# A decoder step on one core: page numbers in registers, compression weights outside the weight ring, and small TensorE work in another order

### What is the reference?

```python
h, gate_ada = ada_norm(x, c, norm_g, w_ada, b_ada)       # mod = silu(c) @ w_ada + b_ada
f, nsa_rows, win_rows, dsa_rows, idx_rows = in_projection(h, w_in, pos)
nsa_all = jnp.concatenate([gather_pages(cache_nsa, page_table), nsa_rows], axis=1)

def compress(rows, pe, w1, w2):                           # once for keys, once for values
    blk = rows[:, blk_idx] + pe[None, None, :, None, :]   # blocks of 32 rows, stride 16
    flat = jnp.swapaxes(blk, 2, 3).reshape(Bx, n_cmp, G, CMP_BLOCK * HEAD_DIM)
    return jax.nn.silu(flat @ w1) @ w2

dots = jnp.einsum('bthd,bsd->bths', idx_q, idx_k).astype(jnp.float32) * (IDX_DIM ** -0.5)
score = jnp.einsum('bths,bth->bts', jax.nn.relu(dots), idx_w.astype(jnp.float32)) * (IDX_HEADS ** -0.5)
_, sel = lax.top_k(score, topk)                           # DSA: 128 of 512 keys, 65 of 260
```

### Which lines change?

Each page number is loaded into a register of SyncE once and used again. The two loads of compression weights (`cmpw`) leave the two-buffer ring for buffer 7, which is the memory of the DSA query heads; the first of them waits until the indexer's sample products, which used that memory, are done, and the other loads take the ring's buffers in alternation without them. In slots 3 and 4 of the small work the raw blocks come earlier, with head transposes or mask expansions after every second one; the hidden layer and the modulation follow, and the remaining heads stand between them and what reads them. Mask expansion moves from slot 5 to slot 4. The selection rounds run ahead of the copy of one head pair in place of ahead of the copies of `ck` and `cvp`.

```diff
@@ _plan_aux
-    queries(3, ROT, range(2))
-    for n in range(4):
-        add(3, "raw", (0, n), "av"[n % 2])
+    def raws(at, which, between):
+        for n in range(4):
+            add(at, "raw", (which, n), "av"[n % 2])
+            if n % 2:
+                add(at, *between[n // 2])
+
+    raws(3, 0, [("q", (ROT, 0), "a"), ("q", (ROT, 1), "v")])
+    add(3, "hid", 0, "a")
+    add(3, "mod", (4, 1), "a")
     queries(3, ROT, range(2, 4))
-    for kind, n, e in (("qs", ROT, "v"), ("hid", 0, "a"), ("mod", (4, 1), "a"), ("ck", 0, "v"), ("modT", (4, 1), "v")):
+    for kind, n, e in (("qs", ROT, "v"), ("ck", 0, "v"), ("modT", (4, 1), "v")):
         add(3, kind, n, e)
-    queries(4, DSAQ, range(2))
-    for n in range(4):
-        add(4, "raw", (1, n), "av"[n % 2])
-    queries(4, DSAQ, range(2, 4))
-    for kind, n, e in (("qs", DSAQ, "v"), ("hid", 1, "a"), ("mod", (5, 0), "a"), ("cvp", 0, "v"), ("cvs", 0, "a"),
-                       ("modT", (5, 0), "v")):
+    raws(4, 1, [("selx", 0, "a"), ("selx", 1, "a")])
+    add(4, "hid", 1, "a")
+    add(4, "mod", (5, 0), "a")
+    queries(4, DSAQ, range(4))
+    for kind, n, e in (("qs", DSAQ, "v"), ("cvp", 0, "v"), ("cvs", 0, "a"), ("modT", (5, 0), "v")):
         add(4, kind, n, e)
-    for kind, n, e in (("mod", (5, 1), "a"), ("selx", 0, "a"), ("selx", 1, "a"), ("modT", (5, 1), "v"),
-                       ("grow", 0, "v"), ("grow", 1, "v"), ("k", WIN, "a"), ("kn", WIN, "v")):
+    for kind, n, e in (("mod", (5, 1), "a"), ("grow", 0, "v"), ("grow", 1, "v"), ("modT", (5, 1), "v"),
+                       ("k", WIN, "a"), ("kn", WIN, "v")):
         add(5, kind, n, e)
@@ slot
+CMPW_SLOT = 7
-    return i % SLOTS
+    if LOADS[i][0] == "cmpw":
+        return CMPW_SLOT
+    return (i - sum(x[0] == "cmpw" for x in LOADS[:i])) % SLOTS
@@ SyncE
             def page(i):
-                return sp.value_load(pages[0:1, i:i + 1], min_val=0, max_val=a["cache_nsa_kv"].shape[1] - 1)
+                if i not in page_of:
+                    page_of[i] = sp.value_load(pages[0:1, i:i + 1], min_val=0, max_val=a["cache_nsa_kv"].shape[1] - 1)
+                return page_of[i]
...
                     elif old[0] == "cmpw":
                         sp.wait_ge(aux_done, AUX_AT[("hid", old[1])] + 1)
+                    elif kind == "cmpw":
+                        sp.wait_ge(aux_done, AUX_AT[("sdots", 0)] + 1)
@@ VectorE, aux
-                    if kind == "ck":
+                    if (kind, n) == ("q", (ROT, 3)):
                         rounds(2, 8)
-                    elif kind == "cvp":
+                    elif (kind, n) == ("q", (DSAQ, 1)):
                         rounds(2, 4)
                         rounds(3, 4)
```

### What did one profiled run look like?

One profiled execution on the slowest core, in us unless ns is written; L12 is line 12 of the kernel. 1 busy time (PEld: TensorE's weight loads), 2 busy tenths in 40 slices (PEclk: granted clock), 3 DMA queues, 4 the chain that ended last, 5 costly groups with the idle time before them and its releaser, 6 DMA issues.

```text
span 604.9 us, 12162 instructions
## 1 busy us (share of the span) xinstructions
PE 573.2 (95%) x4494; PEld 470.1 (78%) x4494; DVE 400.2 (66%) x929; ACT 278.0 (46%) x606; POOL 151.5 (25%) x196
## 2 busy tenths in 40 slices
PE   4999999988999999999999999999999999999996
PEld 1488675765775987786776668998999999998785
DVE  0455116969879546887866764888676786857874
ACT  6233236142221435765656653454735454543443
POOL 1216450360350437553653440000000000000130
PEclk9899999999999989999999999999999999999999
DMA  9992632321442355001301305531434316085003
GB/s 310 385 329 50 255 128 78 103 82 66 153 126 83 101 159 159 2 1 31 112 2 38 104 1 140 141 103 37 143 67 138 73 43 168 1 288 173 1 21 129
DMA packets 52427, 68.40 MB, mean 113 GB/s; under 512 B 5089, under 2 KB 34969, under 8 KB 52208
## 3 DMA queue, kind: packets, MB, share of 16 engines
q1 hardware_dynamic: 49600, 56.59, 31.0%
q10 hardware_dynamic: 1952, 6.60, 3.1%
q0 software_dynamic: 816, 4.43, 1.8%
HBM read 63.02 MB, written 6.66 MB: 115 GB/s over the span
## 4 chain that ended last, share of the span: by engine, by line
PE 49%; DVE 14%; ACT 4%; issue 3%; POOL 1%; DVEq 0%; ACTq 0%; POOLq 0%
PE psum L1257 8%; PE psum L1318 6%; PE psum L1580 5%; PE psum L1548 5%; PE psum L1503 5%; PE psum L1037 4%; PE psum L1039 4%; PE psum L1038 4%; DVE tab L2469 2%; PE psum L1418 2%; DVE w_lo L2145 2%; DVE w_lo L2149 1%; PE psum L1171 1%; PE psum L1624 1%; DVE w_lo L2155 1%
## 5 line engine op out<-in xcount | busy, mean ns | idle before, releaser
L947 POOL TENSOR_TENSOR w_lo<-stage,w_hi 128x1024 fp32r<-128x1024 f32 (+2 forms) x22 | 44.2, 2010 | 106.4 <-ACT w_hi L1726 106.4
L1726 ACT ACTIVATE w_hi<-stage 128x1024 fp32r<-128x1024 f32 (+2 forms) x38 | 37.0, 974 | 72.8 <-PE psum L1039 37.0
L1037 PE MATMUL psum<-w_hi,hT_hi 128*128 128x512 f32 (+3 forms) x192 | 69.6, 362 | 0.3 <-issue 0.3
L1038 PE MATMUL psum<-w_hi,hT_lo 128*128 128x512 f32 (+3 forms) x192 | 67.2, 350 | 0.0
L1039 PE MATMUL psum<-w_lo,hT_hi 128*128 128x512 f32 (+3 forms) x192 | 67.2, 350 | 0.0
L1028 POOL TENSOR_TENSOR y<-y,final_g 128x512 f32<-128x512 f32 (+1 forms) x5 | 7.8, 1584 | 211.6 <-ACT merged L2022 211.6
L1899 ACT ACTIVATE prob<-psum,softmax_stats 128x384 f32<-128x384 f32 (+2 forms) x96 | 49.4, 527 | 7.8 <-DVE softmax_stats L2346 7.7
L1008 POOL TENSOR_SCALAR prob<-prob,softmax_stats,gates 128x384 f32<-128x384 f32 (+2 forms) x64 | 38.8, 621 | 24.2 <-DVE softmax_stats L2393 24.1
L1037 PEld LDWEIGHTS psum<-w_hi,hT_hi 128*128 128x128 f32 x192 | 37.3, 194 | 9.4 <-issue 3.3
L2346 DVE CUSTOM_DVE_ANT_0 psum<-psum,tab 128x128 f32<-128x128 f32 (+5 forms) x78 | 34.6, 490 | 12.6 <-PE psum L1503 8.6
L1039 PEld LDWEIGHTS psum<-w_lo,hT_hi 128*128 128x128 f32 x192 | 37.3, 195 | 4.3
(11 more groups left out here) (392 smaller groups left out, 1533.6 us busy)
## 6 DMA issues: line engine op xcount, KB each, us to landing
stage<-in_w_in SPq DMA_DIRECT2D x10, 1024.0 KB, 5.6
stage<-in_w_ada SPq DMA_DIRECT2D x8, 1024.0 KB, 10.4
stage<-in_w_in SPq DMA_DIRECT2D x10, 512.0 KB, 5.8
tab<-in_w_in SPq DMA_DIRECT2D x4, 1024.0 KB, 5.4
staging<-in_x_prompt ACTq DMA_DIRECT2D x4, 512.0 KB, 6.8
cached<-in_cache_nsa_kv SPq DMA_DIRECT2D x32, 64.0 KB, 2.3
stage<-in_cache_nsa_kv SPq DMA_DIRECT2D x16, 128.0 KB, 2.2
stage<-in_state_nsa_win_kv SPq DMA_DIRECT2D x2, 1024.0 KB, 6.7
```

The source lines that it names most:

```text
L947: last = pool.tensor_tensor(dst, src, hi.bitcast(F32), ALU.subtract)
L1037: mm(out, left[0], right[0], start=first, stop=False, skip_group_check=True)
L1038: mm(out, left[1], right[0], start=False, stop=False, skip_group_check=True)
L1726: last = A(dst, src, ACT.Copy)
```

### How fast was the old version?

| | |
|---|---|
| median of 3 runs | 603.64 us (603.03 to 606.33) |
| profiled execution: its own time, span | 606.73 us, 604.9 us |
| TensorE matmuls (PE) busy | 573.2 us, 95% of the span |
| VectorE (DVE) busy | 400.2 us, 66% |
| ScalarE (ACT) busy | 278.0 us, 46% |
| GpSimd (POOL) busy | 151.5 us, 25% |
| granted TensorE clock, mean | 0.99 of full speed |

### What was predicted before the run?

TensorE was taken to set the pace from 95 to 215 us, with only its short gaps open to change. Gains of 1.9 + 0.7 + 0.7 + 0.5 = 3.8 us gave 599.8 us, between 597.5 and 602.5.

### What happened to the run time?

New time over old: 1.0049, so close to no change.

The changed kernel takes 607.95 us (median of 19 runs) where the kernel before takes 604.95 us (19 runs): a ratio of 1.0049 with a 95% interval of 1.0034 to 1.0064. It is slower by half a per cent. The 603.64 us that the prediction started from was the median of the first three of those runs.

The account below looks back on a forecast made before the run.

Parts of the forecast that it names:

- 1.9 us of a late load: Start of job 3: the wait for split weights, issued behind sixteen page transfers, ends with page numbers in registers; 1.9 us gained.
- 0.7 us ahead of the compressed keys: Between hidden product and what reads its activation: head transposes fill the 1.2 us wait, the third needing a held bank; 0.7 us.
- 0.7 us between raw blocks: Raw blocks of the small products: head transposes between them, same two copying engines, so half of 1.4 us goes; 0.7 us.
- 0.5 us of smaller gaps: Smaller TensorE gaps where the projection jobs run, 95 to 215 us: about 0.5 us may be gained.
- The ring: Loads no longer wait for the compression weights' buffer, but no TensorE gap is put down to those: nothing gained.
- The slower way that was named: Both slots: selection rounds ahead of a head copy outlast the hidden product by up to 1.8 us; 607.2 us, thought unlikely.
- Only its short gaps can be removed or added: Projection jobs, 95 to 215 us: TensorE is nearly always busy and its matmuls are untouched, so only short gaps change.

### Why was the prediction wrong?

The prediction was 599.8 us, 3.8 us faster, from four gains (1.9 us of a late load, 0.7 us ahead of the compressed keys, 0.7 us between raw blocks, 0.5 us of smaller gaps). The kernel became about 3 us slower (604.95 to 607.95 us, ratio 1.0049, 1.0034 to 1.0064). **The main cause is the new order of the small products, above all around the second hidden product (the hidden layer of the compression, in slot 4).** In the trace it opens waits of 1.78 and 1.55 us ahead of the two hidden products, and the second product then runs 3.5 us at half the granted clock: 10.9 us in place of 9.2 us. Moving one modulation product into the second gap, with nothing else changed, brought the kernel to 1.0007 (0.9986 to 1.0028) of the time before, clear of the changed kernel's interval; its hidden product took 9.15 us at full clock. The other two parts of the change are not it: page registers alone gave 0.9996 (0.9963 to 1.0028), and with the old ring put back the loss stayed (1.0036, 1.0012 to 1.0059). With the new order in slots 4 and 5 alone, slot 3 left as before, it was as large as with the whole change (1.0049, 1.0018 to 1.0081).

- **The step that failed: "Raw blocks now have head transposes between them, yet the same two engines copy them: half of 1.4 us, 0.7 us".** I counted who copies, and not which bank each block lands in. The small products rotate through three PSUM banks, and even blocks go to ScalarE, odd ones to VectorE. With one product after every second block, the second and the fourth block are three places apart: the same bank and the same engine. The transpose of the fourth has to wait until VectorE has copied the second, and VectorE waits 0.85 us between its copies, where in slot 4 before it ran both in 3.57 us. The first and the third meet on one bank and on ScalarE in the same way (waits of 0.42 and 0.60 us). With the blocks back to back again that wait was 0.20 us and the gaps ahead of the hidden products 0.75 and 0.54 us.
- **The other half of the same step: what left the place.** Before, two head transposes and the sample heads stood between the last raw block and the hidden product and covered its copy; the gaps from the raw blocks to the hidden product added up to 1.4 us in slot 3 and 1.1 us in slot 4. The change moves them behind the hidden product. I priced only what they cover there. The sums became 2.4 us (0.42 + 0.22 + 1.78) and 2.15 us (0.60 + 1.55): 2.0 us lost where 0.7 us was to be gained.
- **The 0.5 us of smaller gaps didn't come either.** The mask expansion, moved from slot 5 to slot 4, seems to have covered two waits, and no term asked for that: 0.32 us for ScalarE and 0.68 us for GpSimd's split weights stand in slot 5 now, and stood there neither before the change nor with the registers alone. So about 1.0 us of its 1.2 us of TensorE work there came back as waiting. That the expansion covered them is read from the traces; no run moved it alone.
- **The 1.9 us wait at job 3 for a late load: right in kind, too large in size.** The gather of cache pages is issued in 11.5 us in place of 21.1 us, and the wait is gone. But TensorE then reaches the next job's banks before VectorE's rotary work has left them: with the registers alone, the way from that job's sample product (the one each job makes for the samples) to its small products grew from 6.70 to 7.67 us. The term was worth 0.9 us. In time it isn't resolved: with the registers alone the ratio was 0.9996 (0.9963 to 1.0028).
- **The 1.2 us ahead of the compressed keys: 0.3 us and not 0.7 us.** The third product behind the hidden one waits 0.6 us for the bank that the activation reads, as foreseen, and the keys themselves wait another 0.3 us.
- **The ring: rightly put at nothing.** With the compression weights back in it the kernel took 1.0036 (1.0012 to 1.0059) of the time before, about as long as the changed kernel.
- **The slower way that was named was another.** I feared that the selection rounds, put ahead of a head copy, would outlast the hidden product. They were over 1.7 us (slot 3) and 3.2 us (slot 4) before VectorE could make that copy, so they held nobody. (The 11.1 us for them in both slots was also slot 4's alone; in slot 3 they took 10.0 us.) That this way's price, 607.2 us, lies near the measured time is chance.
- **The clock was in no term.** "Only its short gaps can be removed or added" took matmul time as fixed. The hidden product of slot 4 lost 1.7 us to the clock in each of three traces that have the 1.55 us gap ahead of it (the changed kernel, the one with the old ring, the one with the new order in slot 4 alone), and in none of the five others (old order of slot 4, gap filled, or blocks back to back). That the gap brings the clock down is likely from this, and not shown: moving a product also moves everything behind it in time, and the wait of 1.78 us ahead of the first hidden product did no such harm. The Trainium skill, in "TensorE: Matmul & The Clock Gate", section "What's actually happening", says that the clock is gated between two levels by how busy the engine has lately been; the trace agrees: the clock in the second hidden product is 1.00 or, for those 3.5 us, at half (0.51 over the window), and the fall comes right after a stretch with 0.47 us of work in 2 us.

The sum, read from traces between job 2's sample product and the first score product of the attention, with 1.7 us taken off for each half-clock stretch: registers alone are worth -0.8 us (117.5 to 116.7 us), and the new order +2.2 us (to 118.9 us, 0.5 us of it by the end of slot 3, the rest in slots 4 and 5), a net loss of 1.4 us. The half-clock stretch in the hidden product adds 1.7 us. That is 3.1 us, against 3.0 us between the medians. For this the executions of the kernel before must mostly lack such a stretch of their own, though its one trace has one at 217 us. The mean granted clock of each execution speaks for it without proving it: it was 0.990 or less in 17 of 19 of the changed kernel, and 0.991 or more in 35 of 57 of the kernel before.

Two things stay open. With the new order in slot 3 alone (registers kept, old ring) the kernel took 1.0025 (1.0003 to 1.0047) of the time before, although its trace took only 0.6 us more from job 2's sample product to the first score product than with registers alone, at full clock; that trace has the lower clock at 217 and 326 us. And with the raw blocks back to back the gaps ahead of the hidden products shrank, yet the median was 607.75 us at a ratio of 1.0011 (0.9988 to 1.0034), with the lower clock from 154, 219 and 328 us in its trace. What brings the clock down at those places was not found, and so the share of the clock in the medians is not settled run by run.

### What carries over to other kernels?

When small products rotate through a few banks and their copies alternate between engines, write down bank and engine for each place of the list before moving anything: an item inserted at the wrong place can put two blocks of one engine on one bank and turn an overlap into a chain. Before moving work out of a place, ask which wait it was covering there. And a gap of TensorE can have a price beyond its length: read the granted clock behind each one (here one gap of 1.55 us was followed by a loss of 1.7 us, one of 1.78 us by none).

### What did the runs show of the hardware?

- The granted clock fell to half for 3.5 us right behind a gap of 1.55 us (TensorE busy for 0.47 us from 180 to 182 us), although TensorE worked without a break from the end of that gap; so in three of three traces with this gap. It did not fall behind the gap of 1.78 us ahead of the first hidden product in any of the four traces that have it.
- A half-clock stretch also came without a wait: in the kernel before the clock was at half from 217 to 220.5 us, about 1 us after a row of small products without gaps (212 to 216.4 us). With registers alone the same products ran 0.9 us earlier, and it stayed up.
- SyncE issued a page transfer every 1.32 us when it loaded the page number each time (21.13 us for sixteen), and every 0.72 us (11.50 us) with the number kept in a register.
